# The order of the products of one weight piece from the merge gates on, and a fifteenth raw weight slot in place of a sixth buffer of upper halves

## The chip, the cores and the metric

The kernel runs on all 8 cores of one Trainium2 chip. Seven cores take 74 frames each of the prompt (each sees a window of 512 frames), the eighth takes the 64 new frames of the running stream. The cores do not talk to each other; every core reads the whole weight stream from HBM. The metric is the device time in microseconds of the slowest core.

## The reference

One layer of a hybrid encoder, for two request groups that share the weights. Cut to what matters here:

```
mod = silu(c) @ w_ada + b_ada ; shift, scale, gate = split(mod, 3)
h = rmsnorm(x) * (1 + scale) + shift
z = h @ w_in        # q, k, v, f_logit, g_a, glu_in, g_b, m_a, m_b
attn = forgetting_attention(rmsnorm(q), rmsnorm(k), v, log_sigmoid(f_logit + b_f))
y_a = attn * silu(g_a)
u = ga_lin * sigmoid(ga_gate) ; cv = silu(layernorm(depthwise_conv31(u)))
y_b = cv * silu(g_b)
p_a = y_a @ w_oa ; p_b = y_b @ w_ob
merged = sigmoid(m_a) * p_a + sigmoid(m_b) * p_b
x = x + gate * (merged @ w_out)
```

All tensors are fp32; D = 2048, 8 heads of 128, 1024 convolution channels.

## The kernel before

**The stream.** All weights are cut into 338 pieces of 512 KB (16 of them, "kv0", have 448 KB), which SyncE loads in one fixed order into a ring of RING = 14 raw slots `w_raw`. Pieces 0 to 79 are the modulation ("ada", multiplied as they are) and the first keys and values. Pieces 80 to 209 mix chunks of the input projection ("chunk", 512 output columns by two blocks of 128 rows) with "kv" pieces (128 output columns by eight blocks) of the later heads and with "gate" pieces, which VectorE sums without TensorE. From piece 210 (FIRST_M, the merge gates "ma" and "mb") on there are only pieces of one form: 64 of the merge gates, 32 of the two branch projections "pa" and "pb", 32 of the output projection "out", the last of which is piece 337. Below, "piece 176" is the piece at that place of the stream.

**Splitting.** A product is made at fp32 accuracy from three products of a faster type. ScalarE copies a landed piece into an upper half (`hi`, L714, into one of PARTS = 6 buffers `w_hi`). VectorE then subtracts it from the raw piece and writes the lower half over the raw slot (`lo`, L947, `w_lo`). TensorE multiplies x_hi by w_hi, x_lo by w_hi, and x_hi by w_lo: for a chunk piece 6 products of 512 columns, for a kv piece 24. Only then is the raw slot free (semaphore `w_used`), and SyncE may load the piece that is 14 places further on. The upper half of a piece may be written once the piece that is PARTS places ahead among the split ones is multiplied.

**What sets the order.** Every engine runs one list. At step n ScalarE and VectorE first run what the planner put there (the norms, softmax, gates, the convolution's turns), and then the `hi` or `lo` of the pieces in `AHEAD[n]`: up to LEAD = PARTS - 1 split pieces further than n before the merge gates, and LEAD_M = 4 from there on. So with the change LEAD becomes 4 too. The last VectorE steps of a column block of the output are y_gated (L1223) and y_out (L1227).

GpSimd computes the depthwise convolution (L697, L703) in two runs, about from 265 us and from 376 us on.

Of the kernel before, what the change touches and what calls it, by code (L numbers as in the profile page):

```python
# [25 lines left out]
F32 = mybir.dt.float32  # L26
# [7 lines left out]
KT = D // P  # L34
H = 8
# [25 lines left out]
UW = 1024  # L61
RING = 14
PARTS = 6
LANDED = RING - 4
# [296 lines left out]
def build(nc, a, o):  # L361
    ctx = ExitStack()
    with ctx:
# [176 lines left out]
        def width(n):  # L540
            return KV0_W if STREAM[n][0] == "kv0" else UW

        def chunk_bank(name, c):

            i = CHUNKS.index((name, c))
            return i % 2 if i < TWO_BANKS else (i - TWO_BANKS) % 3

        def out_bank(j):

            return B_F + j if j < 2 else j - 2  # L550
# [17 lines left out]
        def _(sp):  # L568
# [63 lines left out]
            for n in range(2, len(STREAM)):  # L632
                if n >= RING:
                    wait_used(n - RING)
                if n == FIRST + PARTS:
                    for what in ("past_k_shared", "past_k", "past_v_shared", "past_v"):
# [70 lines left out]
        def _(act):  # L707
            def hi(n):

                s, w = SPLIT[n], width(n)  # L710
                act.wait_ge(*slot_landed(n))
                if s >= PARTS:
                    act.wait_ge(w_used, s - PARTS + 1)
                act.activation(w_hi[:, s % PARTS, 0:w], w_raw[:, n % RING, 0:w], ACT.Copy).then_inc(hi_ready, 1)  # L714

# [218 lines left out]
        def _(dve):  # L934
# [8 lines left out]
            def lo(n):  # L943

                s, w = SPLIT[n], width(n)
                dve.wait_ge(hi_ready, s + 1)
                dve.tensor_tensor(w_lo[:, n % RING, 0:w], w_raw[:, n % RING, 0:w], w_hi[:, s % PARTS, 0:w].bitcast(F32), ALU.subtract).then_inc(lo_ready, 1)  # L947

# [290 lines left out]
        def _(pe):  # L1239
# [147 lines left out]
            def stage(what, *arg):  # L1387
# [81 lines left out]
                if what == "turn_merged":  # L1469
# [8 lines left out]
                    mm.then_inc(mg_turned, 1)  # L1478

            def piece(n):  # L1480
                kind, *arg = STREAM[n]
                pe.wait_ge(lo_ready, SPLIT[n] + 1)
                if kind == "kv":
# [10 lines left out]
                if kind == "chunk":  # L1494
# [3 lines left out]
                    if q == 0:  # L1498
# [8 lines left out]
                        else:  # L1507
                            pe.wait_ge(m_ready, last[-1] - GATED + 1)
                    for kk in range(CK):
                        k = CK * q + kk  # L1510
                        for m, (x, w) in enumerate(frames_first(n, (h_hi, h_lo))):
                            mm = pe.matmul(ps[0:WIN - first, chunk_bank(name, c)], x[:, k, first:WIN], w[:, CW * kk:CW * (kk + 1)],  # L1512
                                           start=(k == 0 and m == 0), stop=(k == KT - 1 and m == 2))
                if kind in ("pa", "pb"):

                    j, r = arg
                    b = kind == "pb"
                    if r == 0:
# [5 lines left out]
                        if j >= 2:  # L1524
                            pe.wait_ge(m_evac, 2 * (j - 1))
                    for kk in range(CK):
                        k = CK * r + kk
                        for m, (x, w) in enumerate(frames_first(n, (yb_hi, yb_lo) if b else (ya_hi, ya_lo))):
                            mm = pe.matmul(ps[0:OWN, 2 * (j % 2) + b], x[:, k], w[:, CW * kk:CW * (kk + 1)],  # L1529
                                           start=(k == 0 and m == 0), stop=(k == H - 1 and m == 2))  # L1530
                if kind == "out":
# [5 lines left out]
                    if q == 0 and j >= 2:  # L1537
                        pe.wait_ge(m_evac, 2 * KT // HC)
                    for kk in range(CK):
                        k = CK * q + kk  # L1540
                        for m, (x, w) in enumerate(frames_first(n, (mg_hi, mg_lo))):
                            mm = pe.matmul(ps[0:OWN, out_bank(j)], x[:, k], w[:, CW * kk:CW * (kk + 1)],  # L1542
                                           start=(k == 0 and m == 0), stop=(k == KT - 1 and m == 2))
                mm.then_inc(w_used, 1)
# [125 lines left out]
```

## Time and profile before

| | |
|---|---|
| median of 3 runs | 626.81 us (626.09 to 628.47) |
| the profiled execution, its own time | 626.72 us |
| its span on the slowest core (core 0) | 625.0 us |
| spans of the 8 cores | 619.8 to 625.0 us |
| mean granted TensorE clock of core 0 | 0.979 |
| read from HBM per core | 190.62 MB, 307 GB/s over the span |

The time of the profiled execution is 1.7 us longer than the span, which runs from the first to the last instruction. In the profile PE is TensorE, PEld its weight loads, DVE VectorE, ACT ScalarE, POOL GpSimd, SP SyncE; "DMA share" is the mean busy share of the core's 16 DMA engines in a stretch. Records of matrix products overlap by design, so that the step from one start to the next is the price of a product and not its length.

### The profile page before, as it was taken

The page shows a single profiled execution, that of the slowest core. Times are in us where ns is not written, and L with a number is a line of the kernel's source. Part 1 is how long each engine was busy: PE and PEld are TensorE (multiplying, and loading weights), DVE is VectorE, ACT ScalarE, POOL GpSimd, SP SyncE. Part 2 cuts the span into 40 slices and gives each one's busy share as a digit, 9 for nine tenths or more (in the row PEclk, how much of TensorE's full clock was granted, in tenths as well). Part 3 has the DMA queues.
Part 4 walks back from the last instruction along what each step waited for, and adds up shares of the span by engine and source line. Part 5 has one row for each costly group of instructions (what it writes and reads, how often), then busy time and mean ns, then how long its engine had stood idle before and what let it go on. Part 6 is the DMA issues. An engine that isn't in the chain of part 4 may idle for free.

```text
span 625.0 us, 8541 instructions; the slowest of 8 cores (619.8 to 625.0 us)
## 1 busy us (share of the span) xinstructions
PE 590.5 (94%) x3146; PEld 395.6 (63%) x3146; DVE 474.2 (76%) x500; ACT 368.8 (59%) x466; POOL 177.4 (28%) x147
## 2 busy tenths in 40 slices
PE   6488999999999999999999999999999999899987
PEld 4144666667777677676777777776665656555554
DVE  2533333334878778799999998869899888789896
ACT  4432333336665665755655384566966996567673
POOL 3000000000000000099999709999940000000000
PEclk9669999999999999999999999999999999999999
DMA  8999999999999999999999999978999999999992
GB/s 226 301 335 315 337 337 314 338 337 321 334 299 276 317 306 344 306 304 298 319 323 282 298 344 284 303 272 263 328 309 336 338 328 309 323 329 345 321 332 90
DMA packets 58941, 192.53 MB, mean 308 GB/s; under 512 B 10144, under 2 KB 11552, under 8 KB 58313
## 3 DMA queue, kind: packets, MB, share of 16 engines
q1 hardware_dynamic: 58900, 191.99, 96.0%
q8 instruction: 25, 0.41, 0.3%
q14 instruction: 16, 0.13, 0.1%
HBM read 190.62 MB, written 1.34 MB: 307 GB/s over the span
## 4 chain that ended last, share of the span: by engine, by line
PE 63%; DMA 22%; DVE 8%; SPq 3%; issue 2%; ACT 2%; ACTq 0%; DVEq 0%
PE ps L1512 25%; DMA w_raw<-in_w 22%; PE ps L1493 16%; PE ps L1304 8%; DVE w_lo L947 6%; PE ps L1430 2%; PE ps L1274 2%; PE ps L1449 2%; SPq L630 2%; PE ps L1542 1%; ACT w_hi L714 1%; PE ps L1529 1%; PE ps L1322 1%; PE ps L1427 1%; PE ps L1437 1%
## 5 line engine op out<-in xcount | busy, mean ns | idle before, releaser
L947 DVE TENSOR_TENSOR w_lo<-w_raw,w_hi 128x1024 fp32r<-128x1024 f32 (+1 forms) x242 | 318.1, 1343 | 73.2 <-ACT w_hi L714 72.4
L714 ACT ACTIVATE w_hi<-w_raw 128x1024 fp32r<-128x1024 f32 (+1 forms) x242 | 248.1, 1049 | 157.1 <-DMA w_raw<-in_w 85.2
L697 POOL TENSOR_TENSOR taps<-ext,conv_w 128x296 f32<-128x296 f32 x62 | 80.0, 1292 | 282.2 <-DVE ext L1106 277.7
L1512 PE MATMUL ps<-w_hi,h_hi 128*74 128x512 f32 (+1 forms) x288 | 114.9, 399 | 1.0 <-DVE w_lo L947 0.9
L1512 PE MATMUL ps<-w_lo,h_hi 128*74 128x512 f32 (+1 forms) x288 | 113.0, 392 | 0.0
L1512 PE MATMUL ps<-w_hi,h_lo 128*74 128x512 f32 (+1 forms) x288 | 112.8, 392 | 0.0
L703 POOL TENSOR_TENSOR acc<-taps,acc 128x296 f32<-128x296 f32 x58 | 87.1, 1501 | 0.0
L1512 PEld LDWEIGHTS ps<-w_hi,h_hi 128*74 128x74 f32 (+1 forms) x288 | 42.8, 148 | 25.4 <-DVE w_lo L947 5.4
L1512 PEld LDWEIGHTS ps<-w_lo,h_hi 128*74 128x74 f32 (+1 forms) x288 | 42.7, 148 | 23.5
L1493 PE MATMUL ps<-h_hi,w_hi 128*128 128x512 f32 x144 | 56.9, 395 | 0.0
L1493 PE MATMUL ps<-h_hi,w_lo 128*128 128x512 f32 x144 | 56.2, 390 | 0.0
L1493 PE MATMUL ps<-h_lo,w_hi 128*128 128x512 f32 x144 | 56.1, 390 | 0.0
L1512 PEld LDWEIGHTS ps<-w_hi,h_lo 128*74 128x74 f32 (+1 forms) x288 | 42.8, 149 | 20.5
L959 DVE SCALAR_TENSOR_TENSOR gate_acc<-w_raw,c_silu,gate_acc 128x1024 f32<-128x1024 f32 x32 | 47.5, 1483 | 0.4 <-DVE nat L1096 0.4
L1274 PE MATMUL ps<-w_raw,c_pad 128*32 128x256 f32 x512 | 38.2, 423 | 7.6 <-DMA w_raw<-in_w 7.5
L1304 PE MATMUL ps<-h_hi,w_hi 128*128 128x512 f32 x98 | 41.1, 420 | 0.0
L1304 PE MATMUL ps<-h_lo,w_hi 128*128 128x512 f32 x98 | 38.4, 391 | 0.0
L1304 PE MATMUL ps<-h_hi,w_lo 128*128 128x512 f32 x98 | 38.3, 391 | 0.0
L1274 PEld LDWEIGHTS ps<-w_raw,c_pad 128*32 128x32 f32 x512 | 13.9, 114 | 30.2 <-DMA w_raw<-in_w 17.3
L757 ACT ACTIVATE x_t<-x_t,shift_s,scale_c 128x448 f32<-128x448 f32 x16 | 12.1, 758 | 34.9 <-DVE scale_c L997 34.9
L1493 PEld LDWEIGHTS ps<-h_hi,w_hi 128*128 128x128 f32 x144 | 27.1, 188 | 5.7
L1493 PEld LDWEIGHTS ps<-h_hi,w_lo 128*128 128x128 f32 x144 | 27.0, 188 | 5.7
(193 smaller groups left out, 740.9 us busy)
## 6 DMA issues: line engine op xcount, KB each, us to landing
w_raw<-in_w SPq DMA_DIRECT2D x322, 512.0 KB, 13.1
w_raw<-in_w_kv SPq DMA_DIRECT2D x16, 448.0 KB, 12.6
x_t<-in_x SPq DMA_DIRECT2D x4, 1024.0 KB, 11.6
past_v<-in_past_v SPq DMA_DIRECT2D x8, 320.0 KB, 10.2
past_k<-in_past_k SPq DMA_DIRECT2D x8, 288.0 KB, 12.7
past_v<-in_past_v SPq DMA_DIRECT2D x8, 256.0 KB, 11.8
past_k<-in_past_k SPq DMA_DIRECT2D x8, 224.0 KB, 12.9
x_own<-in_x_own SPq DMA_DIRECT2D x1, 512.0 KB
```

The costliest lines, as they stand in the source:

```text
L630: sp.dma_start(dst[:], a[name]).then_inc(const_in, 16)
L697: pool.tensor_tensor(taps[:, w % 2], ext[:, four, w:w + OWN], conv_w[:, four, w:w + 1].broadcast_to([P, HC, OWN]), ALU.mult).then_inc(conv ...
L703: pool.tensor_tensor(acc[:] if w < W else cv[:, four], taps[:, (w - 1) % 2], acc[:] if w > 1 else conv_w[:, four, W:W + 1].broadcast_to([P ...
L714: act.activation(w_hi[:, s % PARTS, 0:w], w_raw[:, n % RING, 0:w], ACT.Copy).then_inc(hi_ready, 1)
L947: dve.tensor_tensor(w_lo[:, n % RING, 0:w], w_raw[:, n % RING, 0:w], w_hi[:, s % PARTS, 0:w].bitcast(F32), ALU.subtract).then_inc(lo_ready, 1)
L959: dve.scalar_tensor_tensor(out=dst, in0=w_raw[:, n % RING], scalar=c_silu[:, k:k + 1], in1=dst, op0=ALU.mult, op1=ALU.add).then_inc(gate_s ...
L1274: mm = pe.matmul(ps[TC * j:TC * (j + 1), B_SS, 0:2 * P], c_pad[:, CK * q + j // 2], w_raw[:, n % RING, 2 * P * j:2 * P * (j + 1)], start=( ...
L1304: mm = pe.matmul(ps[:, j], w[:, P * j:P * (j + 1)], x[:, k], start=False, stop=(k == KT - 1 and m == 2))
L1430: mm = pe.matmul(ps[0:OWN, b, 0:n], qn[:, t], past_k[:, at - WIN:at - WIN + n] if at else kn[:], start=False, stop=True)
L1449: mm = pe.matmul(ps[0:OWN, B_AV, 0:P], p_t[:, j], v_tok[:, j] if j < ST else past_v[:, j - ST], start=(j == 0), stop=(j == KEY_T - 1))
L1493: mm = pe.matmul(ps[:, B_KV], w[:, P * kk:P * (kk + 1)], x[:, k], start=(k == 0 and m == 0), stop=(k == KT - 1 and m == 2))
L1512: mm = pe.matmul(ps[0:WIN - first, chunk_bank(name, c)], x[:, k, first:WIN], w[:, CW * kk:CW * (kk + 1)], start=(k == 0 and m == 0), stop= ...
```

## The change

Three things change. (1) The ring has 15 raw slots and there are 5 buffers of upper halves. LEAD follows as 4; LANDED as 11. (2) From piece 210 on a piece's products run in another order: first the four with the upper half, for which only `hi` is waited for, then the two with the lower half, behind a wait for `lo`. Before, the six ran block by block, all behind a wait for `lo`. (3) The last piece is split in two halves of 512 columns. One condition that places the loads of the first cached keys is written with the new sizes and falls on the same `w_used` wait as before.

```diff
-RING = 14
-PARTS = 6
+RING = 15
+PARTS = 5
...
+        def halves(n):
+
+            return [slice(0, CW), slice(CW, UW)] if n == len(STREAM) - 1 else [slice(0, width(n))]
...
-                if n == FIRST + PARTS:
+                if n == FIRST + RING - PIECES:
...
-                act.activation(w_hi[:, s % PARTS, 0:w], w_raw[:, n % RING, 0:w], ACT.Copy).then_inc(hi_ready, 1)
+                for part in halves(n):
+                    act.activation(w_hi[:, s % PARTS, part], w_raw[:, n % RING, part], ACT.Copy).then_inc(hi_ready, 1)
...
-                dve.wait_ge(hi_ready, s + 1)
-                dve.tensor_tensor(w_lo[:, n % RING, 0:w], w_raw[:, n % RING, 0:w], w_hi[:, s % PARTS, 0:w].bitcast(F32), ALU.subtract).then_inc(lo_ready, 1)
+                for i, part in enumerate(halves(n)):
+                    dve.wait_ge(hi_ready, s + i + 1)
+                    dve.tensor_tensor(w_lo[:, n % RING, part], w_raw[:, n % RING, part], w_hi[:, s % PARTS, part].bitcast(F32), ALU.subtract).then_inc(lo_ready, 1)
...
+            def high_first(n, bank, parts, own, k0, last):
+
+                hi, lo = w_hi[:, SPLIT[n] % PARTS], w_lo[:, n % RING]
+                for kk in range(CK):
+                    if kk < len(halves(n)):
+                        pe.wait_ge(hi_ready, SPLIT[n] + kk + 1)
+                    for i, x in enumerate(parts):
+                        pe.matmul(ps[0:OWN, bank], x[:, k0 + kk, own], hi[:, CW * kk:CW * (kk + 1)], start=(k0 + kk == 0 and i == 0), stop=False)
+                for kk in range(CK):
+                    if kk < len(halves(n)):
+                        pe.wait_ge(lo_ready, SPLIT[n] + kk + 1)
+                    mm = pe.matmul(ps[0:OWN, bank], parts[0][:, k0 + kk, own], lo[:, CW * kk:CW * (kk + 1)], start=False, stop=(k0 + kk == last))
+                return mm
...
             def piece(n):
                 kind, *arg = STREAM[n]
-                pe.wait_ge(lo_ready, SPLIT[n] + 1)
+                if n < FIRST_M:
+                    pe.wait_ge(lo_ready, SPLIT[n] + 1)
...
+                    if n >= FIRST_M:
+                        mm = high_first(n, chunk_bank(name, c), (h_hi, h_lo), slice(OWN0, WIN), CK * q, KT - 1)
...
-                        for m, (x, w) in enumerate(frames_first(n, (mg_hi, mg_lo))):
-                            mm = pe.matmul(ps[0:OWN, out_bank(j)], x[:, k], w[:, CW * kk:CW * (kk + 1)],
-                                           start=(k == 0 and m == 0), stop=(k == KT - 1 and m == 2))
+                    mm = high_first(n, out_bank(j), (mg_hi, mg_lo), slice(0, OWN), CK * q, KT - 1)
```

VectorE's list where the first chunk pieces are split (the w_lo rows of 1024 columns are pieces 80 and on), before:

```order
L947 TENSOR_TENSOR w_lo<-w_raw,w_hi 128x896
L947 TENSOR_TENSOR w_lo<-w_raw,w_hi 128x1024 x5
L1041 COPY kv_raw<-ps 128x512 x3
L947 TENSOR_TENSOR w_lo<-w_raw,w_hi 128x1024
L1121 TENSOR_SCALAR sel<-ones,sel_col 128x74
```

And after:

```order
L953 TENSOR_TENSOR w_lo<-w_raw,w_hi 128x896
L953 TENSOR_TENSOR w_lo<-w_raw,w_hi 128x1024 x4
L1047 COPY kv_raw<-ps 128x512 x3
L953 TENSOR_TENSOR w_lo<-w_raw,w_hi 128x1024
L1127 TENSOR_SCALAR sel<-ones,sel_col 128x74
```

One w_lo less stands ahead of the three copies. From there the two lists read alike up to the entry of the merge gates, so that each w_lo row holds the piece that stood one w_lo row earlier before. At that entry the missing one is made up. Before:

```order
L1132 SCALAR_TENSOR_TENSOR kn<-kv_raw,qk_g,sq 128x512
L947 TENSOR_TENSOR w_lo<-w_raw,w_hi 128x1024
L1138 TENSOR_TENSOR kn<-kn,past_k 128x448
L1151 TENSOR_TENSOR v_tok<-ps,past_v 128x512
L947 TENSOR_TENSOR w_lo<-w_raw,w_hi 128x1024 x5
```

And after:

```order
L1138 SCALAR_TENSOR_TENSOR kn<-kv_raw,qk_g,sq 128x512
L953 TENSOR_TENSOR w_lo<-w_raw,w_hi 128x1024 x2
L1144 TENSOR_TENSOR kn<-kn,past_k 128x448
L1157 TENSOR_TENSOR v_tok<-ps,past_v 128x512
L953 TENSOR_TENSOR w_lo<-w_raw,w_hi 128x1024 x5
```

Two w_lo stand where one stood, and behind this place both lists have the same pieces in the same rows. ScalarE's list (w_hi) moves in the same way. On TensorE the last piece (of "out", into the last column block) reads, before, with its wait:

```order
L1542 MATMUL ps<-w_hi,mg_hi 74x512 [waits lo_ready]
L1542 MATMUL ps<-w_hi,mg_lo 74x512
L1542 MATMUL ps<-w_lo,mg_hi 74x512
L1542 MATMUL ps<-w_hi,mg_hi 74x512
L1542 MATMUL ps<-w_hi,mg_lo 74x512
L1542 MATMUL ps<-w_lo,mg_hi 74x512
```

And after, the last but one and the last:

```order
L1493 MATMUL ps<-w_hi,mg_hi 74x512 [waits hi_ready]
L1493 MATMUL ps<-w_hi,mg_lo 74x512
L1493 MATMUL ps<-w_hi,mg_hi 74x512
L1493 MATMUL ps<-w_hi,mg_lo 74x512
L1497 MATMUL ps<-w_lo,mg_hi 74x512 [waits lo_ready]
L1497 MATMUL ps<-w_lo,mg_hi 74x512
L1493 MATMUL ps<-w_hi,mg_hi 74x512 [waits hi_ready]
L1493 MATMUL ps<-w_hi,mg_lo 74x512
L1493 MATMUL ps<-w_hi,mg_hi 74x512 [waits hi_ready]
L1493 MATMUL ps<-w_hi,mg_lo 74x512
L1497 MATMUL ps<-w_lo,mg_hi 74x512 [waits lo_ready] x2
```

The number of products is the same; four of the six now stand ahead of the wait for the lower half.

## Rows read from the trace of the kernel before

**Rows 1.** Busy time by stretch: us; busy of PE, PEld, DVE, ACT, POOL; clock; DMA.
```profile
160.00:260.00 100.00, 99.69 (x486) 73.24 (x484) 78.53 (x89) 65.78 (x86) 0.00 (x0) 1.00 1.01 311
260.00:360.00 100.00, 100.00 (x503) 74.47 (x501) 99.34 (x86) 55.62 (x73) 88.84 (x62) 1.00 0.99 306
404.00:436.00 32.00, 32.00 (x159) 22.44 (x158) 27.24 (x22) 18.68 (x22) 31.06 (x25) 1.00 0.83 272
436.00:456.00 20.00, 19.78 (x101) 12.62 (x100) 17.83 (x13) 18.04 (x22) 19.45 (x14) 1.00 0.98 325
456.00:472.00 16.00, 16.00 (x78) 10.05 (x77) 16.00 (x15) 11.39 (x13) 4.83 (x3) 1.00 0.96 301
472.00:520.00 48.00, 46.63 (x203) 28.17 (x202) 42.91 (x40) 43.71 (x54) 0.00 (x0) 1.00 1.00 335
520.00:600.00 80.00, 75.06 (x321) 43.63 (x320) 67.76 (x68) 53.43 (x57) 0.00 (x0) 1.00 1.00 326
```

**Rows 2.** The chain that ended last, from 580 us: start, length, what.
```profile
592.34 17.75 DMA w_raw<-in_w
610.08 0.02 issue
610.11 1.07 ACT w_hi L714
...
612.35 0.69 DVE y_gated L1223
613.03 0.02 issue
613.06 0.69 DVE y_out L1227
613.75 1.15 DVE w_lo L947
614.89 0.04 issue
614.94 5.77 PE ps L1542 x24
```

**Rows 3.** DMA issues in 440:460 (first) and 540:560: count, size, us to landing.
```profile
w_raw<-in_w SPq DMA_DIRECT2D x12, 512.0 KB, 7.1
...
w_raw<-in_w SPq DMA_DIRECT2D x12, 512.0 KB, 18.1
```

**Rows 4.** VectorE: the w_lo behind piece 108's; then around piece 115, its own first.
```profile
209.82 1.23 DVE L947 TENSOR_TENSOR w_lo<-w_raw,w_hi 128x1024 fp32r<-128x1024 f32 x1 [2.68 <-ACT w_hi L714]
...
218.97 1.21 DVE L947 TENSOR_TENSOR w_lo<-w_raw,w_hi 128x1024 fp32r<-128x1024 f32 x1
220.10 0.62 DVE L1138 TENSOR_TENSOR kn<-kn,past_k 128x448 f32<-128x448 f32 x1
221.00 1.23 DVE L947 TENSOR_TENSOR w_lo<-w_raw,w_hi 128x1024 fp32r<-128x1024 f32 x1 [0.28 <-ACT w_hi L714]
```

**Rows 5.** TensorE: first product of piece 108, of piece 115, and two of piece 176.
```profile
209.95 0.40 PE L1493 MATMUL ps<-h_hi,w_hi 128*128 128x512 f32 x1
...
220.84 0.39 PE L1493 MATMUL ps<-h_hi,w_hi 128*128 128x512 f32 x1
...
344.27 0.40 PE L1512 MATMUL ps<-w_hi,h_hi 128*104 128x512 f32 x1
344.51 0.39 PE L1512 MATMUL ps<-w_hi,h_lo 128*104 128x512 f32 x1
```

**Rows 6.** VectorE around piece 176 (its w_lo is the first line).
```profile
340.85 1.85 DVE L947 TENSOR_TENSOR w_lo<-w_raw,w_hi 128x1024 fp32r<-128x1024 f32 x1
342.63 0.15 DVE L1158 RECIPROCAL stat_inv<-stat_sum 74x1 f32<-74x1 f32 x1
342.70 1.63 DVE L959 SCALAR_TENSOR_TENSOR gate_acc<-w_raw,c_silu,gate_acc 128x1024 f32<-128x1024 f32 x1
344.25 0.68 DVE L1151 TENSOR_TENSOR v_tok<-ps,past_v 128x512 f32<-128x512 f32 x1
344.86 1.25 DVE L947 TENSOR_TENSOR w_lo<-w_raw,w_hi 128x1024 fp32r<-128x1024 f32 x1
```

**Rows 7.** ScalarE, and behind it VectorE, between the two places.
```profile
254.61 0.60 ACT L855 ACTIVATE kv_raw<-ps 128x512 f32<-128x512 f32 x1 [0.40 <-PE ps L1493]
...
258.60 2.00 ACT L714 ACTIVATE w_hi<-w_raw 128x1024 fp32r<-128x1024 f32 x2
...
259.68 2.36 DVE L947 TENSOR_TENSOR w_lo<-w_raw,w_hi 128x1024 fp32r<-128x1024 f32 x2 [3.04 <-ACT w_hi L714]
```

**Rows 8.** VectorE's stat_max and the scores product that it waits for.
```profile
329.84 1.27 DVE L1142 TENSOR_REDUCE stat_max<-ps 74x1 f32<-74x1088 f32 x1
...
327.00 1.14 PE L1430 MATMUL ps<-past_k,qn 128*74 128x512 f32 x4
```

**Rows 9.** ScalarE's last w_hi; each begins when its piece has landed.
```profile
611.86 1.06 ACT L714 ACTIVATE w_hi<-w_raw 128x1024 fp32r<-128x1024 f32 x1 [0.69 <-DMA w_raw<-in_w]
613.10 1.06 ACT L714 ACTIVATE w_hi<-w_raw 128x1024 fp32r<-128x1024 f32 x1 [0.18 <-DMA w_raw<-in_w]
...
615.62 1.06 ACT L714 ACTIVATE w_hi<-w_raw 128x1024 fp32r<-128x1024 f32 x1 [0.20 <-DMA w_raw<-in_w]
```

**Rows 10.** The page's group of the convolution's first operation on GpSimd.
```profile
L697 POOL TENSOR_TENSOR taps<-ext,conv_w 128x296 f32<-128x296 f32 x62 | 80.0, 1292 | 282.2 <-DVE ext L1106 277.7
```

More of the change, by code:

```diff
@@ L708, in hi @@
             def hi(n):
-                s, w = SPLIT[n], width(n)
+                s = SPLIT[n]
                 act.wait_ge(*slot_landed(n))
@@ L943, in lo @@
             def lo(n):
-                s, w = SPLIT[n], width(n)
-                dve.wait_ge(hi_ready, s + 1)
-                dve.tensor_tensor(w_lo[:, n % RING, 0:w], w_raw[:, n % RING, 0:w], w_hi[:, s % PARTS, 0:w].bitcast(F32), ALU.subtract).then_inc(lo_ready, 1)
+                s = SPLIT[n]
+                for i, part in enumerate(halves(n)):
+                    dve.wait_ge(hi_ready, s + i + 1)
+                    dve.tensor_tensor(w_lo[:, n % RING, part], w_raw[:, n % RING, part], w_hi[:, s % PARTS, part].bitcast(F32), ALU.subtract).then_inc(lo_ready, 1)
             def gate(n):
@@ L1508, in piece @@
                             pe.wait_ge(m_ready, last[-1] - GATED + 1)
-                    for kk in range(CK):
+                    for kk in range(CK if n < FIRST_M else 0):
                         k = CK * q + kk
@@ L1525, in piece @@
                             pe.wait_ge(m_evac, 2 * (j - 1))
[L1526 to L1530, printed above, removed]
+                    mm = high_first(n, 2 * (j % 2) + b, (yb_hi, yb_lo) if b else (ya_hi, ya_lo), slice(0, OWN), CK * r, H - 1)
                 if kind == "out":
@@ L1538, in piece @@
                         pe.wait_ge(m_evac, 2 * KT // HC)
-                    for kk in range(CK):
-                        k = CK * q + kk
-                        for m, (x, w) in enumerate(frames_first(n, (mg_hi, mg_lo))):
-                            mm = pe.matmul(ps[0:OWN, out_bank(j)], x[:, k], w[:, CW * kk:CW * (kk + 1)],
-                                           start=(k == 0 and m == 0), stop=(k == KT - 1 and m == 2))
+                    mm = high_first(n, out_bank(j), (mg_hi, mg_lo), slice(0, OWN), CK * q, KT - 1)
                 mm.then_inc(w_used, 1)
```

## The prediction

> **What bounds the kernel now.** I read the busy time by stretch first, since the share over the whole span hides that the limit changes. From 160 to 436 us TensorE has no idle time: 99.69 of 100 us, 100 of 100, 32 of 32 [rows 1]. VectorE is as full from 260 to 360 us (99.34 of 100), while GpSimd's convolution runs. The DMA engines, busy everywhere else, fall to a share of 0.83 from 404 to 436 us [rows 1]: all 14 slots hold landed pieces, and SyncE waits for TensorE to free one. From there they are busy to the end: 0.98, 0.96, then 1.00 [rows 1]. TensorE is no longer full there (75.06 of 80 us), and in the chain that ended last the end hangs on a load that was under way for 17.75 us [rows 2]. So the program has two halves. Up to about 436 us TensorE sets the time; what it loses there moves everything behind it. From 436 us on the loads set it, and only what is landed by then, and the tail behind the last landing, count.
>
> The tail: ScalarE starts the last w_hi at 615.62 [rows 9], but TensorE is behind. It waited for the lower half of piece 334, which VectorE made only after y_gated and y_out of the block before (612.35 to 614.89), and then ran 24 products in 5.77 us without a pause [rows 2].
>
> **The new slot.** While the DMA engines starve, one more slot holds one more landed piece when they come back to full work. It is worth the time of one piece at their full rate. From 472 to 600 us that is (48 x 335 + 80 x 326) / 128 = 329 GB/s, and 524.3 KB take 1.59 us. Bounds: the last pieces land 1.24 us apart (611.86 to 613.10, rows 9); at the starved rate of 272 GB/s a piece takes 1.93 us. I take **-1.6 us** (-1.2 to -1.9). The Trainium skill (DMA: Bandwidth & Descriptors, Where 436 GB/s comes from) puts the HBM side at about 358 GB/s per core when both cores of a stack stream, which as an estimate would make the slot worth 1.46 us; the trace does not reach that figure as a mean, so the measured rate stands in the sum.
>
> Right after the starvation the queue is shallow (7.1 us from issue to landing, against 18.1 later, rows 3), and the share is 0.98 over 20 us and 0.96 over 16 us: 0.4 + 0.6 = 1.0 us idle [rows 1]. With a slot more and a `w_used` that comes up to four products earlier, some of it goes. Nothing to all of it; I take half, **-0.5 us**.
>
> **The missing buffer.** The order shows the cost. Before the merge gates every w_lo, and every w_hi, is one place later in its engine's list. A list cannot run a slot later than it does now, since the slot holds an earlier piece with the same buffer to wait for. So a piece's lower half is ready at the latest when that of the next split piece is ready now. Where that is later than TensorE's start of the piece, TensorE stalls, and it has no idle time in which to win that back. Product order does not help here, as these pieces still wait for `lo` ahead of all products.
>
> I compared the two times for every split piece from 80 to 209. They cross for eight pieces, in two regions. Three are between 209 and 221 us. The first is piece 108: its w_lo moves to the row that ends at 209.82 + 1.23 = 211.05 [rows 4], its first product starts at 209.95 [rows 5]: 1.1 us late. The worst is piece 115: the moved w_lo ends at 222.23 [rows 4], the first product starts at 220.84 [rows 5]: 1.4 us late. Five are between 305 and 345 us, since VectorE is full there. The worst is piece 176: the next w_lo starts at 344.86 and ends at 346.11, behind gate_acc and v_tok [rows 6]; the first product starts at 344.27 [rows 5]: 1.8 us. Everywhere else the margin is positive.
>
> How the two add up depends on whether VectorE's list has moved with TensorE in between. It has: at 254.61 ScalarE waits for a product, runs without a gap to the w_hi at 258.60, and VectorE stands idle for 3.04 us until that w_hi is done [rows 7]. So VectorE enters the full stretch 1.4 us late less the crumbs of idle time in it, some 0.1 us, and piece 176 comes at 1.3 + 1.8 = 3.1 us. Within a region the stalls do not add: VectorE's list, being full, is not slowed by TensorE, and the largest crossing covers the others. I take **+3.1 us**; below, 1.8 us if VectorE enters unmoved; above, the sum of all crossings, next section.
>
> From the merge gates on LEAD_M is 4 in both kernels, the lists are equal, and the wait for a buffer moves from the sixth to the fifth piece back. It delays only w_hi whose w_lo stands later in VectorE's full list anyway; no cost.
>
> **Product order.** Four products ahead of the wait let a waiting TensorE end a piece up to 4 x 0.24 = 0.96 us earlier (step 344.27 to 344.51 in rows 5; nearer 0.23 over the 24 products). Up to 436 us the pieces concerned have their lower halves ready, so nothing; between 436 and 600 us the loads set the pace and it hides behind them. At the tail it counts. Piece 334's lower half is ready at 614.89 as now, since VectorE's list is the same. Behind it TensorE has two products of that piece and 18 of the next three, 20 in place of 24: 20/24 x 5.77 = 4.8 us, an end at 619.7 instead of 620.71. Without the first product's longer start it is 619.5. **-1.1 us** (-0.9 to -1.3).
>
> **The two halves of the last piece.** Each half of w_hi and w_lo pays its fixed part again. The bound below is nothing, above about 0.3 us (twice the 0.15 us of VectorE's smallest operations, rows 6). TensorE reaches this piece's lower products at about 619, and VectorE is through by 613.75 + 4 x 1.15 + 0.3 = 618.7 [rows 2], so it is covered: 0.
>
> **Sum**, against the profiled execution's own 626.72 us (span 625.0; the median of the runs is 626.81): 626.72 - 1.6 - 0.5 + 3.1 - 1.1 = **626.6 us**. A measurement of this kernel can tell about 0.5%, 3.1 us, from no change.
>
> **Rivals.**
> - *The stalls add up* (slower). VectorE's own steps wait for TensorE too. The tightest is stat_max at 329.84, 1.7 us after the scores of 328.14 [rows 8], while TensorE then runs about 1.5 us later relative to VectorE. If it runs 0.2 us later than that, VectorE stops as well, its list moves, and the crossings add instead of covering one another. The eight, 9.1 us together (the first 1.1, the last 1.8 us, rows 4 to 6), would give 626.72 - 3.2 + 9.1 = 632.6 us. It decides from about 6.3 us of stalls on. For it: the margin is thin. Against it: it is the only step of that stretch that comes so close behind its product, and a stop of some tenths moves VectorE's list by some tenths.
> - *No stall* (faster). If the pieces that now land earlier let ScalarE and VectorE run ahead of their present slots, the crossings go: 626.72 - 3.2 = 623.5 us. Against it: both crossings stand behind steps that are not waiting for a landing (gate_acc, v_tok, rows 6), and at the later one VectorE has no idle time.
> - *The ring limits the rate.* If the loads of the last 150 us went at a pace set by how many are under way, 15 slots for 14 would give 7% of it, up to 10 us: 617 us. Against it: 7.1 us and 18.1 us from issue to landing go with nearly the same rate, 325 and 326 GB/s [rows 1, 3].
> - *GpSimd stretches the moved w_lo.* Beside GpSimd a w_lo takes 1.85 us, elsewhere 1.21 to 1.25 [rows 4, 6]. If the w_lo behind v_tok, now 1.25 us long, meets GpSimd after the move, the stall grows by 0.6 us: 627.2 us. The Trainium skill (SBUF — State Buffer, SBUF: two separate sides) has the shared port pair as a lock held for a whole instruction, with the loser fully blocked. By that rule the penalty could be one GpSimd instruction; the mean of its first kind is 1.29 us [rows 10], which would give 627.9 us. The longest w_lo shown here is 0.6 us above the short ones, so the row bears out less than that.
>
> **How the numbers follow.** The forecast (with the GpSimd case, 625 to 628.5): 0.57. Stalls adding up, 629 to 633: 0.22. No stall or a small one, 623 to 624.5: 0.15. The ring limiting the rate: 0.03. Something unseen on the slow side: 0.03. The range of 8 in 10 reaches into both neighbours: 623.4 to 630.4. Slower by over 0.5% (above 629.9) takes most of the second case and the last, and of the forecast's upper tail: 0.23. Faster (below 623.7): 0.16. Within: 0.61.
>
> **What would show it.** TensorE with idle time between 160 and 360 us, waiting for w_lo, some 3 us in all, near 220 us and 300 to 345 us: 1.4 then 3.1 us late against now; a first product of piece 176 near 347.4. A DMA share from 404 to 436 us still below 0.9. Last w_hi start near 616.6, and the end 4.0 us behind it rather than 5.1. The prediction is wrong if TensorE stays full up to 360 us, if its delay there is 5 us or more, or if pieces land faster than 1.5 us each after 472 us.

## The result and the profile after

| | before | after |
|---|---|---|
| median | 626.78 us (22 runs) | 624.90 us (22 runs) |
| ratio after to before | | 0.9970, 95% interval 0.9960 to 0.9981 |
| profiled execution, its own time | 626.72 us | 623.72 us |
| its span on the slowest core | 625.0 us (core 0) | 622.0 us (core 4) |
| spans of the 8 cores | 619.8 to 625.0 us | 619.1 to 622.0 us |

The medians are of all runs, while all ratios leave out the executions of 640 us and more that most kernels had, so that a ratio is not the quotient of two medians. The change is a gain of 1.9 us, 0.3%, inside the 0.5% that I had set as what one measurement can tell; 22 runs of each tell it. The forecast was 626.6 us, within 623.4 to 630.4. So the time came out in the range, 1.7 us below the forecast, and one term of the sum was off by that much.

Busy time by stretch after, on core 0, the core of [rows 1] (us; busy of PE, PEld, DVE, ACT, POOL; clock; DMA share; GB/s):

```profile
160.00:260.00 100.00, 100.00 (x487) 73.40 (x486) 78.61 (x88) 66.15 (x86) 0.00 (x0) 1.00 1.01 312
260.00:360.00 100.00, 98.88 (x494) 73.14 (x493) 99.47 (x86) 54.59 (x72) 88.88 (x62) 1.00 0.99 310
404.00:436.00 32.00, 32.00 (x158) 22.45 (x158) 27.22 (x21) 19.80 (x23) 31.06 (x24) 1.00 0.83 252
436.00:456.00 20.00, 20.00 (x104) 13.30 (x103) 19.02 (x15) 17.61 (x22) 19.53 (x13) 1.00 1.00 318
456.00:472.00 16.00, 15.70 (x75) 9.56 (x74) 16.00 (x14) 12.40 (x13) 6.76 (x5) 1.00 0.98 326
472.00:520.00 48.00, 45.94 (x200) 27.68 (x199) 42.31 (x40) 43.59 (x53) 0.00 (x0) 1.00 1.00 331
520.00:600.00 80.00, 79.40 (x349) 48.18 (x348) 74.23 (x75) 58.30 (x61) 0.00 (x0) 1.00 1.01 328
```

Three things are to be seen. TensorE is full from 160 to 260 us: the first of the two stalls that I forecast, near 220 us, is not there. From 260 to 360 us it lacks 1.12 us, and before it lacked nothing. And from 436 us on the DMA engines are at 1.00 and 0.98 where they were at 0.98 and 0.96; their rate behind 472 us is the same (331 and 328 GB/s, against 335 and 326), so more slots do not make the loads faster.

The waits of TensorE from 260 to 360 us, core 0 (engine, line, what it waited for: us in total, times, longest); the kernel before has no row of PE there:

```profile
PE ps L1514 <- DVE w_lo L953: 0.9, 1, 0.9
PE ps L1533 <- DVE w_lo L953: 0.2, 1, 0.2
```

The two waits, in the timelines of TensorE and of VectorE (start, length; in brackets the idle time before it and its releaser):

```profile
303.22 0.39 PE L1533 MATMUL ps<-w_lo,h_hi 128*74 128x512 f32 x1
304.53 0.50 PE L1514 MATMUL ps<-h_hi,w_hi 128*128 128x512 f32 x1 [0.92 <-DVE w_lo L953]
304.87 0.40 PE L1514 MATMUL ps<-h_lo,w_hi 128*128 128x512 f32 x1
...
343.73 0.40 PE L1533 MATMUL ps<-w_lo,h_hi 128*104 128x512 f32 x1
344.32 0.49 PE L1533 MATMUL ps<-w_hi,h_hi 128*104 128x512 f32 x1 [0.20 <-DVE w_lo L953]
```

```profile
301.88 0.82 DVE L1144 TENSOR_TENSOR kn<-kn,past_k 128x448 f32<-128x448 f32 x1
302.62 1.85 DVE L953 TENSOR_TENSOR w_lo<-w_raw,w_hi 128x1024 fp32r<-128x1024 f32 x1
304.40 1.17 DVE L1131 TENSOR_TENSOR sq_lo<-sq,sq_hi 128x512 fp32r<-128x512 f32 x1
```

At 304.53 TensorE starts piece 157 (a kv piece) when its w_lo, 1.85 us long beside GpSimd, has ended at 304.47. The second is piece 176. The idle time that is shown (0.92) is shorter than the step: from start to start 1.31 us against 0.23, and 0.34 for the next; so 1.2 us are lost at piece 157, and 0.59 - 0.23 + 0.1 = 0.5 us at piece 176. Between them piece 164 ends 0.2 us late. (Piece by piece against a core of the kernel before that waits nowhere.)

The end, in the chain that ended last (core 4), against [rows 2]:

```profile
610.29 0.69 DVE y_gated L1229
610.98 0.02 issue
611.00 0.69 DVE y_out L1233
611.69 1.14 DVE w_lo L953
612.84 0.04 issue
612.88 0.68 PE ps L1497 x2
613.56 0.93 PE ps L1493 x4
614.50 0.47 PE ps L1497 x2
614.96 0.92 PE ps L1493 x4
615.89 0.46 PE ps L1497 x2
616.35 0.92 PE ps L1493 x4
617.27 0.48 PE ps L1497 x2
617.75 0.02 issue
```

Behind the w_lo of piece 334 now stand 20 products, 4.87 us (612.88 to 617.75); before it was 24 in 5.77 us.

**A ledger for all experiments.** Single executions scatter by a microsecond or two, but the traces have every core's time at which a piece's last product was done. The differences of these times, as means over the 8 cores of the profiled execution, separate the terms. A core that waits nowhere takes 119.80, 27.66, 34.96 and 89.31 us for the four stretches. "Tail" is from the last landing to the last product; "79 to last landing" starts at the last product of piece 79.

```
us, mean over 8 cores   79-143 143-157 157-176 176-217 | 79 to last landing | tail
before                  120.26  27.66   35.47   89.33  |      451.89        | 4.89
after                   119.87  28.87   35.67   89.33  |      450.70        | 3.89
after, second profile   119.86  28.86   35.69   89.33  |      451.52        | 3.96
5 buffers               119.81  28.85   35.68   89.34  |      452.62        | 4.74
lists moved, 6 buffers  119.82  28.87   35.68   89.34  |      453.61        | 5.24
only VectorE's moved    120.73  28.96   35.68   89.33  |      453.88        | 4.94
exchange, old order     119.81  28.85   35.70   89.33  |      450.44        | 4.87
order alone             120.52  27.66   35.50   89.33  |      451.33        | 3.89
last piece whole        120.05  28.87   35.68   89.33  |      450.76        | 3.91
order everywhere, 15/5  119.82  27.66   35.85   90.07  |      450.30        | 3.68
 the same, second       119.83  27.66   35.95   89.32  |      450.14        | 3.81
order everywhere, 16/4  119.87  29.19   36.10   91.14  |      454.15        | 4.00
order everywhere, 14/6  121.07  27.66   35.34   89.33  |      451.26        | 3.93
```

### The profile page after: what moved, and what is told of

It is laid out like the page before. It is cut to its first block, busy times and chain, and to the rows that moved or that the text cites. A ratio compares the mean times of both kernels' runs of the same rounds, so it can differ in the third digit from the quotient of the medians.

```text
span 622.0 us, 8544 instructions; the slowest of 8 cores (619.1 to 622.0 us)
## 1 busy us (share of the span) xinstructions
PE 589.2 (95%) x3146; PEld 396.9 (64%) x3146; DVE 474.7 (76%) x501; ACT 370.3 (60%) x467; POOL 179.4 (29%) x147
## 4 chain that ended last, share of the span: by engine, by line
PE 54%; DMA 19%; DVE 18%; SPq 3%; issue 2%; ACT 2%; DVEq 0%; ACTq 0%
DMA w_raw<-in_w 17%; PE ps L1533 12%; DVE w_lo L953 12%; PE ps L1514 11%; PE ps L1493 9%; PE ps L1310 6%; PE ps L1497 5%; DVE gate_acc L965 3%; PE ps L1280 3%; DMA past_v<-in_past_v 2%; SPq L634 2%; PE ps L1328 2%; ACT w_hi L719 2%; PE ps L1436 1%; PE ps L1455 1%
## 5 line engine op out<-in xcount | busy, mean ns | idle before, releaser
L701 POOL TENSOR_TENSOR taps<-ext,conv_w 128x296 f32<-128x296 f32 x62 | 83.7, 1351 | 282.3 <-DVE ext L1112 277.7
L1533 PE MATMUL ps<-w_hi,h_hi 128*74 128x512 f32 (+1 forms) x160 | 64.0, 400 | 0.2 <-DVE w_lo L953 0.2
L1533 PE MATMUL ps<-w_lo,h_hi 128*74 128x512 f32 (+1 forms) x160 | 63.0, 394 | 0.0
L1533 PE MATMUL ps<-w_hi,h_lo 128*74 128x512 f32 (+1 forms) x160 | 62.8, 392 | 0.0
L1493 PE MATMUL ps<-w_hi,h_hi 128*74 128x512 f32 x128 | 50.6, 395 | 0.2 <-ACT w_hi L719 0.2
L1493 PE MATMUL ps<-w_hi,h_lo 128*74 128x512 f32 x128 | 50.1, 392 | 0.0
L1280 PE MATMUL ps<-w_raw,c_pad 128*32 128x256 f32 x512 | 36.0, 414 | 7.0 <-DMA w_raw<-in_w 5.9
L1497 PE MATMUL ps<-w_lo,h_hi 128*74 128x512 f32 x128 | 40.0, 393 | 0.3 <-DVE w_lo L953 0.2
L1533 PEld LDWEIGHTS ps<-w_lo,h_hi 128*74 128x74 f32 (+1 forms) x160 | 24.4, 153 | 12.4
L1533 PEld LDWEIGHTS ps<-w_hi,h_hi 128*74 128x74 f32 (+1 forms) x160 | 24.5, 153 | 11.7 <-DVE w_lo L953 0.9
## 6 DMA issues: line engine op xcount, KB each, us to landing
w_raw<-in_w SPq DMA_DIRECT2D x322, 512.0 KB, 14.6
past_k<-in_past_k SPq DMA_DIRECT2D x8, 224.0 KB, 16.2
```

What stands on the lines that cost most here:

```text
L701: pool.tensor_tensor(taps[:, w % 2], ext[:, four, w:w + OWN], conv_w[:, four, w:w + 1].broadcast_to([P, HC, OWN]), ALU.mult).then_inc(conv ...
L1280: mm = pe.matmul(ps[TC * j:TC * (j + 1), B_SS, 0:2 * P], c_pad[:, CK * q + j // 2], w_raw[:, n % RING, 2 * P * j:2 * P * (j + 1)], start=( ...
L1493: pe.matmul(ps[0:OWN, bank], x[:, k0 + kk, own], hi[:, CW * kk:CW * (kk + 1)], start=(k0 + kk == 0 and i == 0), stop=False)
L1497: mm = pe.matmul(ps[0:OWN, bank], parts[0][:, k0 + kk, own], lo[:, CW * kk:CW * (kk + 1)], start=False, stop=(k0 + kk == last))
```

## The experiments

Ratios are to the kernel before on the same chip, in the same call, with the 95% interval. All kernels compute the whole layer.

**1. The missing buffer alone** (14 slots, 5 buffers, old order).

```diff
-PARTS = 6
+PARTS = 5
...
-                if n == FIRST + PARTS:
+                if n == FIRST + RING - PIECES:
```

> The kernel before with 5 buffers of upper halves in place of 6 (LEAD 4 with it), 14 raw slots and the old product order: the missing buffer alone. Theory A (a list position costs only where VectorE's list is full; near 220 us the lists ran ahead instead, since ScalarE's own steps no longer stand behind a w_hi that waits for a landing): piece 115 multiplied as in the kernel before within 0.3 us, piece 176 later by 1.4 us, the end later by 1.4 us: about 628.2 for 626.8, ratio 1.002. Theory B (the term as predicted, and the fifteenth slot hid half of it by landing pieces earlier): piece 115 later by 1.4 us, piece 176 by 3.1 us, the end at 629.9, ratio 1.005.

Measured: 628.07 us for 627.21, ratio 1.0023 (1.0006 to 1.0040), which is 1.4 us. From piece 143 to 157 it takes 28.85 us for 27.66, on every core (28.82 to 28.88), and no core loses time at piece 115, which ends 63.2 us behind piece 79 as on a core of the kernel before that waits nowhere. (As a mean it is 0.45 us earlier than before, since half of the cores waited there before, so piece 176 comes 1.0 us later behind piece 79, and not the 1.4 us that I had expected; more in experiment 5.) Theory A holds in its main point. The slot hid nothing of the stall: theory B is out.

**2. The lists moved, no buffer missing.**

```diff
-LEAD = PARTS - 1
+LEAD = PARTS - 2
```

> The kernel before with all 6 buffers and 14 slots, but LEAD 4 in place of 5: the lists of ScalarE and VectorE move as in the changed kernel, and no buffer is missing. Theory A (the place in the list is what costs): the same as with 5 buffers, piece 176 later by 1.4 us and the end by 1.4 us, 628.2. Rival (the wait for the buffer costs, as ScalarE's w_hi then waits for the product of the fifth piece back): piece 176 within 0.3 us of the kernel before, the end at 626.8.

Measured: ratio 1.0027 (1.0010 to 1.0043), and the same stretches to 0.02 us. Waits of TensorE from 160 to 360 us, core 0:

```profile
PE ps L1493 <- DVE w_lo L947: 0.9, 1, 0.9
PE ps L1512 <- DVE w_lo L947: 0.2, 1, 0.2
```

These are the two waits of the changed kernel. So what costs is the place in the lists (experiment 5 shows that it is w_lo's in VectorE's). The sixth buffer as such is worth nothing here.

**3. The exchange alone** (15 slots, 5 buffers, old order, whole last piece).

```diff
-RING = 14
-PARTS = 6
+RING = 15
+PARTS = 5
```
(and the condition of experiment 1)

> 15 raw slots and 5 buffers of upper halves with the old product order and a whole last piece: the exchange alone. Theory A: landings from 473 us on 2.1 us earlier by the slot and the fuller queue, less 1.4 us for the stall at 300 to 345 us: last landing 0.7 us earlier, the tail from last landing to last product 4.9 us as before, 626.1 us, ratio 0.999. Rival C (the exchange is worth nothing by itself; what the changed kernel gained came with the product order, which frees slots earlier): last landing as in the kernel before or later, 626.8 us or more.

Measured: ratio 0.9988 (0.9969 to 1.0007), -0.75 us; against experiment 1 of the same call the last landing is 452.62 - 450.44 = 2.2 us earlier behind piece 79, with the same stalls. That is the slot by itself. The tail is 4.87 us, as before. By the time alone rival C, that the exchange is worth nothing, is within the interval. The landings speak against it: single profiles of one kernel differ by 0.8 us, but the last landing is at 450.4 to 451.5 us in the four profiles with 15 slots and the two stalls, and at 452.6 and 453.6 us in the two with 14 slots and the same stalls.

**4. The product order and the halves alone** (14 slots, 6 buffers).

```diff
-RING = 15
-PARTS = 5
+RING = 14
+PARTS = 6
```
(against the changed kernel)

> The new product order from the merge gates on and the two halves of the last piece, with 14 slots and 6 buffers: the order alone. Theory A: landings as in the kernel before within 0.3 us, tail from last landing to last product 3.9 us for 4.9, 625.8 us, ratio 0.998. Rival C (the order also frees slots earlier and feeds the loads after 436 us): last landing 0.7 us or more earlier besides, 625.0 us or less.

Measured: 625.66 us, ratio 0.9975 (0.9960 to 0.9990), -1.6 us. The tail is 3.89 us for 4.89. The rest, 0.6 us in landings, is within what single profiles of one kernel differ by (0.8 us between the two of the changed kernel), so rival C is neither shown nor excluded for that rest. The tail in its chain:

```profile
613.52 1.15 DVE w_lo L953
614.67 0.04 issue
614.71 0.69 PE ps L1497 x2
...
619.10 0.48 PE ps L1497 x2
619.57 0.02 issue
```

From 614.71 to 619.57 are 4.86 us for 20 products.

**5. Only VectorE's list moved** (14 slots, 6 buffers; `make_ahead` is the loop that fills AHEAD, as a function of LEAD).

```diff
+AHEAD = make_ahead(LEAD)
+AHEAD_LO = make_ahead(LEAD - 1)
...
-                for m in AHEAD.get(n, []):
+                for m in AHEAD_LO.get(n, []):
```
(in VectorE's list; its first line likewise)

> The kernel before with 14 slots and 6 buffers; ScalarE's list stays as it is (w_hi five pieces ahead), only VectorE's w_lo move one place later, as in the changed kernel. Theory A (in a full stretch VectorE's place alone costs; where VectorE had idle time, that was the moved w_lo's own wait for an upper half, and it falls away with the move): no stall near 220 us, the two stalls at pieces 157 and 176 as with both lists moved, 1.2 and 0.4 us, the end 1.4 us later, ratio 1.002. Rival D (near 220 us the stall was avoided because ScalarE's own steps came earlier, once its w_hi stood behind them): ScalarE's steps are now as late as in the kernel before, so TensorE stalls 1.4 us near piece 115 and by up to 3 us in all, ratio 1.005.

Measured: ratio 1.0008 (0.9993 to 1.0022). No stall of 1.4 us stands at piece 115 (0.3 us at most there; the piece ends 0.4 us later than before behind piece 79), so rival D falls as I had put it. But it was not wholly wrong: from piece 79 to 143 the cores take 119.8 to 121.6 us, 0.9 us more as a mean than with both lists moved, and by piece 217 this kernel is 2.0 us behind the kernel before, where theory A had 1.4. How long ScalarE's w_hi waited for a landing from 165 to 300 us (us in total, times, longest), first here, then in the kernel before, then in the changed one, core 0 each:

```profile
ACT w_hi L720 <- DMA w_raw<-in_w: 48.1, 32, 3.5
```

```profile
ACT w_hi L714 <- DMA w_raw<-in_w: 37.7, 29, 3.0
```

```profile
ACT w_hi L719 <- DMA w_raw<-in_w: 17.8, 16, 2.9
```

A w_hi five pieces ahead comes to its place in the list before its piece has landed, and ScalarE's own steps wait behind it; four pieces ahead this falls by about half. Up to piece 143 it costs TensorE most at one place: piece 106, behind the scores of the first head, near 206 us. Here on core 1 of experiment 9, where it was worst (ScalarE, then TensorE):

```profile
204.31 1.06 ACT L719 ACTIVATE w_hi<-w_raw 128x1024 fp32r<-128x1024 f32 x1 [1.25 <-DMA w_raw<-in_w]
205.27 0.49 ACT L828 ACTIVATE qn<-ps,q_gs 128x296 f32<-128x296 f32 x1
```

```profile
206.07 0.69 PE L1433 MATMUL ps<-g_rows,sel 128*74 128x512 f32 x3 [1.81 <-issue]
```

The scores need qn. ScalarE makes it only behind the w_hi, which waits for its landing, and TensorE starts 0.31 us after qn has ended, as on four other waiting cores that I compared. With ScalarE's copies five ahead 20 of 32 cores lose 0.2 to 3.7 us at this piece (the kernel before and experiments 4, 5 and 9); with four or three ahead none of 72 does. The profile would make this kernel 1 us slower than that of experiment 2; the timed ratio does not confirm it (1.0008 against 1.0027, with intervals that overlap, from two calls). That stays open.

**6. The upper halves' products first from piece 80 on**, in the changed kernel.

```diff
                     hi, lo = w_hi[:, SPLIT[n] % PARTS], w_lo[:, n % RING]
+                    pe.wait_ge(hi_ready, SPLIT[n] + 1)
+                    for kk in range(KV_K):
+                        k = KV_K * r + kk
+                        for i, x in enumerate((h_hi, h_lo)):
+                            pe.matmul(ps[:, B_KV], hi[:, P * kk:P * (kk + 1)], x[:, k], start=(k == 0 and i == 0), stop=False)
+                    pe.wait_ge(lo_ready, SPLIT[n] + 1)
```
(kv pieces; then the products with `lo`. Chunk pieces go through `high_first` too, and the wait for `lo_ready` ahead of all products is gone.)

> The changed kernel with the upper halves' products first for the chunk and kv pieces from 80 to 209 as well. Theory A: piece 157 is a kv piece, whose 16 products with the upper half take 16 x 0.23 = 3.6 us, so its stall of 1.2 us is gone; piece 176 is a chunk piece, 4 x 0.23 = 0.9 us hide 0.9 of the 1.6 us by which its w_lo is late, and 0.7 us of stall stay. Piece 176 0.7 us earlier than in the changed kernel, and the end 0.7 us: about 624.2 us beside 624.9, ratio to the kernel before 0.996. Rival (VectorE's and ScalarE's steps bound by each other, so that TensorE waits elsewhere as soon as it does not wait there): piece 176 as in the changed kernel, ratio 0.997.

Measured: ratio 0.9942 (0.9922 to 0.9961). The stretch from 143 to 157 is back at 27.66 us on all cores. The profile has a wait that I had not expected, ahead of the scores at 347 us, of 2.8 us on core 0 and shorter on core 4, told in the last section. The second run of it stands beside the changed kernel:

> The changed kernel once more, beside the two below on one chip, as the runs so far were made on different chips, whose times of the kernel before differ by 3 us. Both theories: ratio 0.997 to the kernel before, and piece 176 multiplied 64.5 us behind piece 143 on every core (63.1 in the kernel before, as a mean).

> 15 slots, 5 buffers, upper halves first from piece 80 on, once more. Theory A: 0.7 to 1.0 us faster than the changed kernel of this call (ratio between them 0.9985), piece 176 multiplied 63.6 us behind piece 143; the 3 us for which one core waited at the scores near 347 us in the first profile of it do not come back, as no wait of the program explains them. Rival: they belong to this order, come back on some core, and the two kernels take the same time.

Measured: the changed kernel 625.87 us, ratio 0.9979 (0.9965 to 0.9993); this one 624.89 us, 0.9963 (0.9948 to 0.9979); between them 0.9984, or 1.0 us. The long wait did not come back on any core, but the last section shows that the margin there is thin. From piece 79 to 217 it takes 272.8 us for 273.7. TensorE's only wait for w_lo from 160 to 360 us (core 1):

```profile
PE ps L1497 <- DVE w_lo L953: 0.6, 1, 0.6
```

The wait now stands ahead of the lower half's products of piece 176. The stretches on 8 cores do not overlap: up to piece 217 this kernel is 1.0 us ahead of the changed one, and level with the kernel before. That the 1.0 us reaches the end agrees with the times, but the two ratios' intervals overlap and do not settle it alone.

**7. The exchange once more** (16 slots, 4 buffers, upper halves first everywhere).

```diff
-RING = 15
-PARTS = 5
+RING = 16
+PARTS = 4
```

> The same with the exchange made once more: 16 raw slots and 4 buffers, LEAD 3, upper halves first everywhere. Theory A: one more slot lands the pieces behind 436 us another 1.6 to 2.2 us earlier; the lists before the merge gates move by one place more. From the changed kernel's rows the next w_lo of piece 157 would come 2.5 us behind its start and that of piece 155 2.2 us, less what the products with the upper half hide (3.6 and 0.9 us): 1.3 us of further stall. Together some 0.5 us faster than with 15 slots and the same order, about 623.7 us, ratio 0.995. Rival (with four buffers the copies wait for TensorE, and the loss grows faster than one slot gives): slower than with 15 slots by 1 us or more, 625 us and up.

Measured: 629.26 us, ratio 0.9982 (0.9967 to 0.9998), in the call in which 15 slots had 0.9942: 2.5 us slower. The rival was right. From piece 79 to 217 it takes 276.3 us for 272.8. ScalarE, core 3, 390 to 520 us:

```profile
ACT w_hi L719 <- PE ps L1497: 18.9, 32, 2.9
DVE w_lo L953 <- ACT w_hi L719: 15.0, 18, 2.4
```

The loss has two parts. Up to piece 209, where the lookahead is now three, 2.0 us are lost against 15 slots, mostly between pieces 143 and 157 and on every core (0.2 us of it are the waits for cached keys of the last section): by experiment 2 the lists, moved once more, are the likely cause. From the merge gates on the lookahead is four with four buffers, and the copy waits for the product that frees its buffer, 32 times, and VectorE behind it: 1.5 us more are lost at piece 215, on every core. There the buffer does count. No run has four buffers with unmoved lists.

**8. The last piece whole**, in the changed kernel.

```diff
-            return [slice(0, CW), slice(CW, UW)] if n == len(STREAM) - 1 else [slice(0, width(n))]
+            return [slice(0, CW), slice(CW, UW)] if n == -1 else [slice(0, width(n))]
```

> The changed kernel with the last piece in one w_hi and one w_lo. The halves were put at 0, as VectorE's last lower half is made before TensorE comes to it. Theory A: same time as the changed kernel within 0.3 us, tail from the last landing to the last product 3.9 us. Rival (the halves let TensorE's last products start before the whole piece is split, and that is part of the gain at the tail): 0.5 us or more slower than the changed kernel, tail 4.4 us.

Measured: ratio 0.9958 (0.9943 to 0.9973), tail 3.91 us, for 3.89 and 3.96 with the halves. The halves are worth nothing that can be seen.

**9. The order everywhere, without the exchange** (14 slots, 6 buffers).

> Upper halves first from piece 80 on with 14 slots and 6 buffers: the order everywhere, without the exchange. Theory A: the stalls at pieces 157 and 176 are not there anyway; against the kernel with 15 slots the slot is missing (2.1 us of landings), the 1.0 us of stall at piece 176 too, so 1.1 us slower than with 15 slots and the same order. Rival E (with the order everywhere the exchange no longer pays, since the waits that moved lists took away between pieces 79 and 143, 0.4 us as a mean, are hidden by the order as well): the same time as with 15 slots within 0.5 us.

Measured: 626.23 us, ratio 0.9983 (0.9965 to 1.0001), 1.3 us slower than with 15 slots in the same call; the last landing behind piece 79 is 1.1 us later. Theory A's number; but by another way than I wrote. Piece 79 to 143 takes up to 123.5 us on a core and 121.07 as a mean, 1.2 us more than with the lists moved, all of it at piece 106. So the order does not hide these waits, and rival E's reason is out; by the times alone, with intervals that overlap, it would not be.

## Why the prediction was off by 1.7 us, step by step

- *What bounds the kernel* was right for the two halves of the program. One sentence was read from core 0 alone, "TensorE has no idle time" up to 436 us: in the same execution core 1 needed 36.9 us and core 5 36.7 us for pieces 157 to 176 where core 2 needed 34.96.
- *The new slot and the fuller queue*, -1.6 and -0.5 us: together 2.2 us measured, in the ratios of experiments 1 and 3 (1.0023 less 0.9988) as in their last landings, against 2.1. The intervals of the two ratios leave this 2.2 uncertain by some 1.6 us, so the agreement to 0.1 is partly luck. How they divide was not measured; the DMA share from 436 to 472 us was 0.989 before and 1.001 after as a mean over the cores, 0.4 us of 36.
- *The missing buffer*, **+3.1 us: this is the step that failed.** It measured +1.4 us: by the timed ratio of experiment 1 (0.4 to 2.5 us), and by pieces 143 to 176, which take 64.5 us for 63.1. Of its two places the later one was right: on core 0, from which the 1.8 us was read, pieces 143 to 176 take 64.56 us for 62.79, 1.8 us more, in the steps of the crossings (1.2 us at piece 157, 0.2 at 164, 0.5 at 176), and the largest does cover the others. Over the 8 cores it is 1.4 us net, since cores 1 and 5 lost as much there before. The earlier one was wrong: piece 115 near 220 us, put at 1.4 us and carried into the sum as 1.3, costs 0 to 0.3 us on the cores of the changed kernel, less than 0.1 as a mean (most on a core, in experiment 8, is 1.0 us, and a core of the kernel before has as much). The argument was that the moved w_lo "is ready at the latest when that of the next split piece is ready now". That is true, but I took the bound for the time. It is the time where the list is full. Near 220 us it was not: in [rows 4] VectorE had stood idle for 2.68 us ahead of the row at 209.82, and what it waited for was the w_hi of the very piece that the change moves back. In the changed kernel VectorE's rows there (core 0) are:

```profile
213.70 1.22 DVE L953 TENSOR_TENSOR w_lo<-w_raw,w_hi 128x1024 fp32r<-128x1024 f32 x1
214.84 0.62 DVE L1144 TENSOR_TENSOR kn<-kn,past_k 128x448 f32<-128x448 f32 x1
215.37 1.22 DVE L953 TENSOR_TENSOR w_lo<-w_raw,w_hi 128x1024 fp32r<-128x1024 f32 x1
216.51 0.69 DVE L1131 TENSOR_TENSOR sq_lo<-sq,sq_hi 128x512 fp32r<-128x512 f32 x1
```

  The w_lo behind kn is piece 115's and ends at 216.59; TensorE comes to that piece at 219.21. Against [rows 5] TensorE is 1.63 us earlier on this core, but the slot is 221.00 - 215.37 = 5.6 us earlier. So it moved forward by 4.0 us against TensorE, which turns a crossing of 1.4 us into a margin of 2.6 us. VectorE then entered the full stretch 0.2 us early against TensorE (its first stretched w_lo starts at 264.00 for 265.86), where I had it 1.3 us late. The rival "no stall" had the list run ahead of its slots, but for another reason, that pieces land earlier by the new slot: experiment 1 has no stall at piece 115 without that slot. And I argued against it by the last rows ahead of the slots, which do not wait for a landing, where I had to go back to the last idle time of the list.
- *The moved lists also take waits away.* I had that nowhere. Up to piece 143 it is mostly the wait for qn at piece 106; from 157 to 176 it is a wait for w_lo at piece 164 on cores 1 and 5, and what made that w_lo late was not looked into. With ScalarE's copies four ahead pieces 79 to 143 take 119.8 us on most cores (120.9 us at most), and with five ahead 119.8 to 120.9 us in the kernel before, up to 122.1 us in experiment 4 and up to 123.5 us in experiment 9. The changed kernel loses 1.2 and 0.7 us from piece 143 to 176 against an undisturbed core; the kernel before lost 0.4 us up to piece 143 and 0.5 us from 157 to 176, so that from piece 79 to 217 only 1.0 us shows.
- *Product order*, -1.1 us at the tail: 1.0 us. 20 products in 4.87 us, put at 4.8. The whole of experiment 4 was -1.6 us, with 1.1 in its interval.
- *The halves*, 0: 0 (experiment 8).
- *Sum*: -2.2 + 1.4 - 1.0 = -1.8 us, measured -1.9. Each term has an uncertainty of its own of about 1 us, so this too is closer than the terms are known.
- *Rivals.* "The stalls add up" fell. "The ring limits the rate" fell: 330 GB/s with 14 and 15 slots. "GpSimd stretches the moved w_lo": the w_lo behind v_tok did not meet it (1.25 us long in both kernels); each w_lo of the stretch still is 1.70 us as a mean. By the lock rule of the Trainium skill (SBUF — State Buffer, SBUF: two separate sides) the loss at the stall would have been one GpSimd instruction more, 1.29 us; the stall at piece 176 was 0.5 us in all, so this run does not show it there.
- *What would show it*: three of the marks failed. There is no idle time near 220 us, there are not 3 us in all (1.2 us shown), and the first product of piece 176 starts at 344.32 us and not near 347.4, for 344.27 before. The share from 404 to 436 us is 0.83 on core 0, as before, and 0.86 as a mean, so below 0.9. The end came 617.75 - 614.17 = 3.6 us behind the start of the last w_hi on core 4, put at 4.0; from the last landing it is 3.9 us as a mean.

## What to carry to other kernels

When a piece of work moves one place back in an engine's list, its old neighbour's time is only the latest it can have. Go back to the engine's last idle time in that list: if the wait there was for the thing that is moved, the whole list behind it runs earlier, and only in a stretch without idle time does the bound come true. A deeper lookahead is not free either: a copy that stands in the list before its data has landed holds up the engine's own steps. And if a stall on the second of two operands remains, doing all work with the first operand ahead of the wait took 1.0 us of the 1.4 back here. Last, a ring with more slots lets more loads stand ahead of every other load of the same queue; look at the margin of those too.

## What the runs showed of the hardware

**A load behind more loads.** In experiment 6's first profile TensorE of core 0 stood still at 344.28 us for 2.79 us ahead of the scores. It waited for the cached keys of this head. Their load was issued at 329.56 and took 17.3 us to land, at 346.9 (the two loads of these keys in this stretch take 16.2 and 17.3 us), and the instruction that waits for it (L1423, for these keys and for queries that were long ready) ended then, 343.57 + 3.33 = 346.90:

```profile
329.56 0.98 SPq L595 DMA_DIRECT2D past_k<-in_past_k  x1
```

```profile
L1423 PEldq EVENT_SEMAPHORE  x1: 3332/3332/3332, 343.6 to 343.6; - x1
```

Core 4 waited there too, and so did two cores of experiment 7. This load takes 5.2 to 12.2 us in the six profiles with 14 slots (7.9 as a mean over 48 cores), 7.1 to 17.3 us in the six with 15 (11.5), and 13.1 to 16.8 us with 16 (14.6). It lands 3.6 us or more before TensorE has ended piece 176 with 14 slots, 1.4 us or more before on the other cores with 15, and up to 2.6 us behind it on the waiting ones. So the exchange uses up a margin that it was not asked about. That the load stands behind more pieces in the queue is the likely reason; no run separates it.

**The clock behind a wait.** What followed on core 0 was not expected either. Stretches of that core (columns as in the first table of rows):

```profile
344.00:347.00 3.00, 0.28 (x2) 0.00 (x0) 3.00 (x3) 0.71 (x1) 2.92 (x3) 1.00 0.99 295
347.00:351.00 4.00, 3.93 (x10) 1.47 (x11) 4.00 (x3) 0.88 (x1) 3.92 (x4) 0.62 0.96 269
351.00:355.00 4.00, 4.00 (x19) 3.36 (x18) 3.97 (x6) 1.67 (x3) 3.78 (x4) 0.95 0.98 289
```

After the idle stretch the granted clock was 0.62 over 4 us, that is mostly the lower level of 1.2 GHz, and a product of the scores took 0.85 us from start to start where it takes 0.43. The six products of the scores took 3.47 us in the chain of this core, where such a group takes 1.84 us: 1.6 us more behind a wait of 2.8 us. The waits of 0.9 us at piece 157 were followed by no such fall: 1.00 in the stretches after. But the length of the wait alone does not tell. Behind the wait of 1.81 us on core 1 of experiment 9 the clock fell too, to 0.59, which makes up about half of the 3.7 us lost there; behind one of 2.09 us at the same place, on core 0 of experiment 4, it stayed at 1.00:

```profile
207.00:211.00 4.00, 4.00 (x9) 1.50 (x8) 1.33 (x2) 3.64 (x5) 0.00 (x0) 0.59 0.95 312
```

```profile
207.00:211.00 4.00, 4.00 (x17) 2.37 (x16) 1.33 (x2) 3.87 (x5) 0.00 (x0) 1.00 1.00 327
```

**Calls differ.** The same kernel before had medians of 626.8, 627.2, 627.4 and 629.8 us in the four calls, more than any term of this change, so that only ratios within a call are used above. Whether that is the chip is open.
